# A decoder layer on one core: another order at the entry of the feed-forward part, products of zeros in the head, and token sums one job later at the end

### What is the reference?

```python
n1 = rms_norm(x, g_mix)
h = x + concat(window_attention(n1 @ w_in), gated_norm(retention(n1 @ w_in))) @ w_out
h = h + cross_attend(rms_norm(h, g_xattn), mem_k, mem_v, w_xq, w_xo)   # ends with  @ w_xo
h = h + square(relu(rms_norm(h, g_mlp) @ w_up)) @ w_down               # feed-forward, 1024 -> 4096 -> 1024
y = rms_norm(h, g_final)
# rms_norm(x, g) = x * rsqrt(mean(x * x) + 1e-6) * g
```

### What does the change do?

At the entry, ScalarE rounds the weights of unit 3 before it takes the two roots instead of after, and the operands of the first job are rounded beside the last two units instead of units 4 and 5. VectorE takes the two reciprocals in two different units and the four `x_normed` in pairs in two others, and splits the weights of the first two jobs ahead of the last unit's evacuation; the fifth `x_normed` goes there too. In the head, VectorE clears a tile and TensorE multiplies zeros into a bank that is written afresh later: five products of 256 columns before the first input tile and seven between the third tile and the first weights. At the end, the first token sums are issued one job later, and their scaling too.

```diff
--- before.py
+++ after.py
@@ -1392,12 +1392,12 @@
             for m in range(8):
                 if m < 7:
                     split_hi(act, U_XB + m + 1, 1 - m % 2)
-                if m == 1:
+                if m == 2:
                     act.wait_ge(s_ev, chunks_before(U_XO))
                     norm_root(0)
                     norm_root(1)
-                if m in (4, 5):
-                    operand_hi(0, 0, m - 4)
+                if m > 5:
+                    operand_hi(0, 0, m - 6)
             act.wait_ge(s_mm, chunks_before(U_XB + 7))
             weight_hi(0)
             weight_hi(1)
@@ -1485,9 +1485,16 @@
                     mm = turn(ps[:, 2 + s % 4, j * P:(j + 1) * P], mkvT[:, s // 4 * 8 + s % 2 * 4 + j, s // 2 % 2 * P:(s // 2 % 2 + 1) * P])
                 mm.then_inc(s_mt, 1)
 
+            def zeros(n):
+                for _ in range(n):
+                    pe.matmul(ps[:, 0, 0:2 * P], sq[:, 0:P], sq[:, 0:2 * P], start=True, stop=True)
+
+            pe.wait_ge(S("zeros_made"), 1)
+            zeros(5)
             pe.wait_ge(s_first, 32)
             for t in range(3):
                 turn_x(t)
+            zeros(7)
             first_product(0, 0, lambda: turn_x(3))
             turn_x(4)
             turn_x(5)
@@ -2065,7 +2072,7 @@
                         pe.matmul(out, w_split(whi, j)[:, k, :], x2, start=False, stop=False, skip_group_check=True)
                         mm = pe.matmul(out, w_split(wlo, j)[:, k, :], x1, start=False, stop=k == KH - 1, skip_group_check=True)
                 mm.then_inc(s_job, 1)
-                if j == N_ALL - KH:
+                if j == N_ALL - KH + 1:
                     token_sums(0)
                 if N_ALL - KH < j < N_ALL - 1:
                     y_turn(j - (N_ALL - KH) - 1)
@@ -2125,6 +2132,7 @@
                 pairs(dve, u0, n_units - 2, body)
 
 
+            dve.memset(sq[:, 0:2 * P], 0.0).then_inc(S("zeros_made"), 1)
             dve.memset(mhalf, -0.5).then_inc(S("dve_constants"), 1)
             dve.memset(small[:, 4:5], EPS_N).then_inc(S("dve_constants"), 1)
             dve.memset(sqx, 1.0).then_inc(S("dve_constants"), 1)
@@ -2701,19 +2709,20 @@
             for m in range(8):
                 if m < 7:
                     split_lo(dve, U_XB + m + 1, 1 - m % 2)
+                if m in (2, 3):
+                    invert(3, m - 2)
+                if m in (4, 5):
+                    x_normed(2 * m - 8, 0, 2 * CW)
+                    x_normed(2 * m - 7, 0, 2 * CW)
+                if m > 5:
+                    operand_lo(0, 0, m - 6)
+                if m == 7:
+                    weight_lo(0)
+                    weight_lo(1)
+                    x_normed(KH, 0, 2 * CW)
                 dve.wait_ge(s_mm, chunks_before(U_XB + m + 1))
                 dve.tensor_tensor(hT[:, m, 2 * CW:T], ps[:, m % 2, 0:CW], hT[:, m, 2 * CW:T], ALU.add).then_inc(s_ev, 3)
-                if m == 1:
-                    invert(3, 0)
-                    invert(3, 1)
-                if m == 2:
-                    for k in range(KH):
-                        x_normed(k, 0, 2 * CW)
-                if m in (4, 5):
-                    operand_lo(0, 0, m - 4)
-            weight_lo(0)
-            weight_lo(1)
-            for k in range(KH, KB):
+            for k in range(KH + 1, KB):
                 x_normed(k, 0, 2 * CW)
             weight_lo(2)
             for j in range(N_ALL + 1):
@@ -2732,7 +2741,7 @@
                     weight_lo(j + 3)
                 if j > 2 and final_after(j - 3) is not None:
                     final_sum(final_after(j - 3))
-                if j == N_ALL - 3:
+                if j == N_ALL - 2:
                     y_mean(0)
                 if N_ALL - 2 <= j < N_ALL:
                     y_keep(j - N_ALL + 2)
```

### What did one profiled run look like?

The page is one execution under the profiler, slowest core; times in us unless marked ns, Lnnn a source line. Parts: engine busy times, 40 slices in busy tenths (PEclk is TensorE's granted clock), DMA queues, the critical chain, the costliest instruction groups (busy, mean ns, idle before and its releaser), DMA issues.

```text
span 1443.5 us, 25626 instructions
## 1 busy us (share of the span) xinstructions
PE 1412.1 (98%) x10531; PEld 1345.3 (93%) x10531; DVE 971.1 (67%) x1580; ACT 616.6 (43%) x1081; POOL 374.0 (26%) x361
## 2 busy tenths in 40 slices
PE   7999999999999999999989999999999999999998
PEld 7999888888899988978879999999999999999997
DVE  5544677566755633363258878978697878968797
ACT  6422333333512222242125574456535474356754
POOL 1200011244445300032534313131221313131220
PEclk9999999999999999999999999999999999999999
DMA  7674111122241311146545746464554746464443
GB/s 231 205 205 118 30 30 30 32 76 60 97 131 44 102 30 30 30 153 213 198 125 116 110 89 83 95 90 93 88 88 94 98 92 84 94 90 95 58 61 121
DMA packets 205297, 141.07 MB, mean 98 GB/s; under 512 B 16240, under 2 KB 194608, under 8 KB 204912
## 3 DMA queue, kind: packets, MB, share of 16 engines
q0 software_dynamic: 76128, 64.53, 25.3%
q1 hardware_dynamic: 126864, 70.73, 16.7%
q10 hardware_dynamic: 2192, 4.20, 0.8%
HBM read 126.29 MB, written 14.16 MB: 97 GB/s over the span
## 4 chain that ended last, share of the span: by engine, by line
PE 89%; DVE 7%; issue 2%; POOL 1%; ACT 1%; DMA 0%; SPq 0%; POOLq 0%; DVEq 0%; ACTq 0%
PE ps L2064 14%; PE ps L2066 14%; PE ps L2065 14%; PE ps L372 11%; PE ps L374 11%; PE ps L373 11%; PE ps L1453 4%; PE ps L1842 2%; PE ps L1860 2%; PE ps L1543 1%; PE ps L1569 1%; PE ps L1951 1%; DVE xn L2593 1%; PE ps L1964 1%; DVE wlo L2628 1%
## 5 line engine op out<-in xcount | busy, mean ns | idle before, releaser
L2064 PE MATMUL ps<-tops,whi 128*128 128x264 f32 x1792 | 511.0, 285 | 1.6 <-issue 1.3
L2066 PE MATMUL ps<-tops,wlo 128*128 128x264 f32 x1792 | 509.5, 284 | 0.0
L2065 PE MATMUL ps<-tops,whi 128*128 128x264 f32 x1792 | 508.6, 284 | 0.0
L2064 PEld LDWEIGHTS ps<-tops,whi 128*128 128x128 f32 x1792 | 337.5, 188 | 2.1 <-issue 2.0
L2066 PEld LDWEIGHTS ps<-tops,wlo 128*128 128x128 f32 x1792 | 337.9, 189 | 0.0
L2065 PEld LDWEIGHTS ps<-tops,whi 128*128 128x128 f32 x1792 | 337.7, 188 | 0.1
L994 ACT ACTIVATE whi<-wraw 128x512 fp32r<-128x512 f32 x224 | 140.3, 627 | 208.6 <-PE ps L2066 202.6
L372 PE MATMUL ps<-xhi,whi 128*128 128x352 f32 x624 | 207.9, 333 | 7.2 <-DVE xlo L2145 3.5
L374 PE MATMUL ps<-xhi,wlo 128*128 128x352 f32 x624 | 201.0, 322 | 0.0
L373 PE MATMUL ps<-xlo,whi 128*128 128x352 f32 x624 | 200.7, 322 | 0.0
L2628 DVE TENSOR_TENSOR wlo<-wraw,whi 128x512 fp32r<-128x512 f32 x224 | 153.9, 688 | 18.5 <-ACT whi L994 18.5
(11 more groups left out here) (306 smaller groups left out, 2209.5 us busy)
## 6 DMA issues: line engine op xcount, KB each, us to landing
wraw<-in_w_up POOLq DMA_DIRECT2D x64, 256.0 KB, 4.6
wraw<-in_w_down POOLq DMA_DIRECT2D x64, 256.0 KB, 4.6
wraw<-in_w_up SPq DMA_DIRECT2D x48, 256.0 KB, 2.7
wraw<-in_w_down SPq DMA_DIRECT2D x48, 256.0 KB, 2.8
raw<-in_w_xo SPq DMA_DIRECT2D x16, 512.0 KB
kx<-in_cache_mem_k POOLq DMA_DIRECT2D x16, 512.0 KB, 5.2
raw<-in_w_in SPq DMA_DIRECT2D x14, 512.0 KB
spill<-hT POOLq DMA_DIRECT2D x8, 528.0 KB, 6.8
```

The costliest lines, as they stand in the source:

```text
L2064: pe.matmul(out, w_split(whi, j)[:, k, :], x1, start=k == 0 and i != 1, stop=False, skip_group_check=True)
L2065: pe.matmul(out, w_split(whi, j)[:, k, :], x2, start=False, stop=False, skip_group_check=True)
L2066: mm = pe.matmul(out, w_split(wlo, j)[:, k, :], x1, start=False, stop=k == KH - 1, skip_group_check=True)
```

### What were the times without the change?

| what | us |
|---|---|
| median of 3 runs (1445.81 to 1449.47) | 1446.36 |
| the profiled execution, and its span | 1445.32, 1443.5 |
| TensorE busy, share of the span | 1412.1, 98% |
| VectorE busy, ScalarE busy | 971.1 (67%), 616.6 (43%) |
| share of TensorE in the chain that ended last | 89% |
| entry: weight split for unit 3 on ScalarE (start), on VectorE (start) | 740.23, 744.70 |
| entry: two reciprocals; four `x_normed`, on VectorE | 4.74; 4.73 |
| one 352-column matmul in the chain, late in the kernel | 0.16 |
| one float32 sum over partitions of 352 columns, in the chain | 0.60 |

### What happened to the run time?

Run time went down by 0.66%.

The changed kernel took 1436.98 us (median of 4 runs, 1435.93 to 1437.71) beside 1446.68 us for the kernel before on the same chip: ratio 0.9934, 95% interval 0.9922 to 0.9946, so 7.8 to 11.3 us are gone. The profiled execution took 1436.3 us, its span is 1434.5 us; before it was 1445.32 and 1443.5 us.

The account below looks back on a forecast made before the run. The prediction took TensorE, busy 98% of the span, as the bound. It summed 1446.4 - 7.6 (entry) - 2.0 (head) - 2.4 (end) = 1434.4 us, with a range of 1431.0 to 1438.5 us.

Parts of the forecast that it names:

- The entry, put at 7.6 us: At the feed-forward entry, all 7.0 us of TensorE's waits and 0.6 us of slowly started matmuls would go.
- That ScalarE's early roots and VectorE's order both made the splits late: At the entry, ScalarE rounds unit 3 after the roots; VectorE delays units by 4.74 us of reciprocals, 4.73 us of norming.
- The head, put at 2.0 us: At the kernel's start, zeros holding the clock up save 1.3 us on matmuls and perhaps 0.7 us on earlier turns.
- The end, put at 2.4 us: At the kernel's end, later token sums remove a 1.1 us wait and 1.5 us of slow matmuls; 2.4 us taken.
- The way to slower: Entry stalls move into first jobs; half-clock zeros delay the first product 2.6 us: 1451 us; chance 0.01 of over 0.3% slower.

### Why was the prediction right in direction and range, and where its sum was off?

The main cause of the gain is the new order at the entry of the feed-forward part, with 4.7 us of the 9.0 us between the two profiled spans; with that order alone the entry fell from 40.89 to 36.18 us and the kernel took 1442.24 us. Token sums one job later gave 2.9 us and the zeros in the head 1.3 us of that difference. The forecast was 1434.4 us, the kernel took 1436.98 us.

- **The entry, put at 7.6 us, was mis-sized: it measured 4.7 us.** The step said that TensorE's two weight waits (5.7 us), the wait before the first job (1.3 us) and 0.6 us of slow starts would all go, because each unit of 3.8 us would hold one split and at most 2.4 us of other work on VectorE. Of the 7.0 us of waits 4.8 went, and of the slow starts nothing: outside its waits the entry took 33.8 us before and 33.9 us after. The step took VectorE's durations from stretches in which GpSimd was partly idle. After the change, two norming instructions took 3.02 us and two weight splits of the first jobs 2.60 us, VectorE was busy for 31.21 of the 32 us from 738 to 770 us, and 2.3 us of waits stayed up to 800 us. With GpSimd's squares of the last chunk cut from 352 to 16 columns the same instructions took 1.81 and 1.33 us, the waits fell to 0.2 us, the entry to 32.82 us and the kernel's time to 1432.68 us. So the missing part is VectorE slowed by GpSimd at the same time. The step's own sum also left out the addition on VectorE that empties each unit's bank, 0.53 us, with which a unit comes to 1.2 + 2.4 + 0.5 = 4.1 us and not under 3.8; this alone would not have made stalls, for with the cut squares the two units with a reciprocal still held 4.1 us of VectorE's work and TensorE did not wait. The Trainium skill, GPSIMD Engine Reference, section "Key points", says that GpSimd shares its SBUF interfaces with VectorE and that contention hits instructions with two SBUF inputs; the trace agrees: beside the instructions with two inputs, which were slowed, a reciprocal, which has one, ran next to GpSimd for its first 0.9 us and took 2.34 us, as it did with the short squares.
- **That ScalarE's early roots and VectorE's order both made the splits late** was right, with unequal shares: with ScalarE's roots put back ahead of the weights of unit 3 the entry took 1.15 us longer.
- **The head, put at 2.0 us, was near: the work at 53 us came 1.85 us earlier.** That the total was near is luck in part, for the split of it was wrong. The earlier start gave 1.3 us where 0.7 was put, and the clock 0.5 us where 1.3 was put, since the turn of the fourth tile then waited for the tile's arrival. The two can't be added: without the seven products ahead of the first product, it began at 12.97 us at half the clock, and behind the fourth tile the kernel was no earlier than before. Of the 1.85 us the profiled run kept 1.33 us up to the entry, in small drifts that I cannot put down to one place. With the zeros alone the kernel took 1443.25 us, a ratio of 0.9959 to 0.9984, which is more than its trace accounts for; that part stays open. The three parts alone took 4.5, 3.2 and 3.5 us off the median, 11.1 us together beside 9.7 us for all three at once; their intervals are wide enough for that.
- **The end, put at 2.4 us, measured 2.9 us,** and with it alone the kernel took 1443.58 us. Its two terms, a wait of 1.1 us and 1.5 us of low clock, add up to 2.6 us and not to the 2.4 us taken. The 1.13 us wait and the low clock behind it both went: 22 matmuls in the four microseconds behind the sums became 37, at a granted clock of 1.00 instead of 0.57.
- **The way to slower, stalls moving into the first jobs and zeros at half clock pushing the first product back,** came in small: waits of 0.8 and 0.9 us stood ahead of the first and third job, but the seven zeros took 3.19 us and ended before their successor's operands. Its 1451 us does not follow from its own terms: 1446.4 us and the 2.6 us of delay make 1449.0 us.

### What carries over to other kernels?

When work is spread over an engine so that it fits between the units of another, cost it at the durations it has beside everything that will run at the same time, and take them from the rows where the other engine is busy: here two-input work on VectorE took up to twice as long beside GpSimd's elementwise work. A short wait of TensorE can cost its own length once more in low clock behind it, so a move that takes away 1.1 us may be worth 2.9 us. It need not: behind the 3.6 us stall at the entry in its old order the clock fell in two of three traces (0.89 and 0.95 from 738 to 770 us), and the entry lasted 41.07 and 40.80 us there beside 40.89 us at full clock, since TensorE's next wait for weights, 2.1 us at full clock, shrank to 0.6 us and to none. Filling an idle stretch with products of zeros paid here only where it reached up to the next real product.

### What did the runs show of the hardware that was not expected?

GpSimd's instructions suffer too, and which of the two engines pays went by which had begun first. Two pairs in the changed kernel, a square on GpSimd and a weight split on VectorE:

```profile
742.19 0.77 POOL L782 TENSOR_TENSOR sq<-hT 128x352 f32<-128x352 f32 x1 [2.73 <-issue]
742.23 1.81 DVE L357 TENSOR_TENSOR wlo<-raw,whi 128x1024 fp32r<-128x1024 f32 x1 [0.17 <-ACT whi L352]
...
746.84 1.22 DVE L357 TENSOR_TENSOR wlo<-raw,whi 128x1024 fp32r<-128x1024 f32 x1
747.06 1.63 POOL L782 TENSOR_TENSOR sq<-hT 128x352 f32<-128x352 f32 x1 [2.21 <-issue]
```

A square that began ahead of the split took 0.77 us, and the split 1.81 us; a square that began 0.22 us behind a split took 1.63 us, and the split 1.22 us. In the kernel before, with the other engine idle, they took 0.77 and 1.22 us. With 16 columns a square took 0.21 us, or 1.07 us behind a split. So a short instruction of GpSimd seems to wait for most of a VectorE instruction that began before it; that is how the numbers look, and no run took it apart.

The low clock is not the same in each run. Behind the idle 1.8 us near 415 us the granted clock was 0.75 in one of eight traces and 1.00 in the others; near 380 to 390 us it was 0.83 in two of eight. Each such stretch moved what followed by 1.5 to 1.6 us, as much as a part of this change. The Trainium skill, TensorE: Matmul & The Clock Gate, section "What's actually happening", says that one kernel runs a different number of matmuls at the low clock from run to run; the traces agree, though each is of another kernel: three that share the head of the kernel before have 9, 9 and 11 matmuls of the first product about 0.3 us apart before they come to 0.16 us.
